# RG-LRU, sample HGRN and the memory's keys and values: three stages made one

## The diff under test

The three stages become one, which stands between the sample attentions and the trunk. The PSUM banks are shared out by hand: banks 0 to 3 hold first the memory's turned tokens and then RG-LRU's gates; banks 5 to 7 hold first HGRN's scores and sums and then the memory's products. Each engine has one fixed order for the three parts, below. The arithmetic is the same. In the cut diff `take_rows`, `mix`, `take_rates`, `cube`, `gate_inputs`, `gelu`, `one_less` and `scan` are the blocks of RG-LRU's VectorE program, in the order in which the kernel before has them, and `memory_normed`, `memory_turned`, `memory_out`, `turn_memory`, `sample_scores`, `sample_values` and `sample_sums` those of the other two stages, each under a name.

```diff
-def stage_lru(nc, I, O, S, K):
+def stage_small(nc, I, O, S, K):
...
+        p = r.ps("p", [P, 8, 512])
+        p_g, p_t, p_f = p[:, 0:4, :], p[:, 4, 0:256], p[:, 4, 0:256]
+        m_p_turn, m_p_z, m_p_k = p[:, 0:4, :].rearrange("p (t g) n -> p t (g n)", t=MT), p[:, 5:7, :], p[:, 7, :]
+        p_a, s_p_t, p_u = [p[:, 5, :], p[:, 6, :]], p[:, 7, :], p[:, 5:7, :]
+        p_i, p_j, p_r = p[:, 4, 256:256 + 2 * TS], p[:, 4, 320:320 + 2 * TS], p[:, 4, 384:384 + 2 * TS]
...
+            for n, row in enumerate((R_HQ, R_HF, R_HG)):
+                for c in range(2):
+                    sp.dma_start(z[:, n, c, :], S["feat"][row + c * P:row + (c + 1) * P, L:T]).then_inc(s_loaded, 16)
...
             for c in range(2):
                 f = slice(R_UX + c * P, R_UX + (c + 1) * P)
                 sp.dma_start(xs[:, c, :, 3:], S["feat"][f, L:T].rearrange("p (b t) -> p b t", t=NT)).then_inc(xs_loaded[c], 16)
                 sp.dma_start(xp[:, c, 3:3 + L], S["feat"][f, 0:L]).then_inc(x_loaded[c], 16)
+                if c == 0:
+                    sp.dma_start(m_x[:], I["mem_prompt"].rearrange("(t p) d -> p t d", p=P)).then_inc(mx_loaded, 16)
+                    sp.dma_start(m_gain[:], I["g_mem"].rearrange("(c p) -> p c", p=P),
+                                 allow_slow_non_contiguous=True).then_inc(mx_loaded, 16)
             for c in range(2):
                 sp.dma_start(gate[:, c, :], S["feat"][R_UG + c * P:R_UG + (c + 1) * P, :]).then_inc(g_loaded[c], 16)
+            sp.dma_start(m_w[:], I["xa_wkv"].rearrange("(c p) n -> p c n", p=P)).then_inc(mw_loaded, 16)
+            sp.wait_ge(s_done, 1)
             for c in range(2):
-                sp.wait_ge(y_done, c + 1)
-                sp.dma_start(S["group"][G_LRU + c * P:G_LRU + (c + 1) * P, :], th[:, c, :]).then_inc(stored, 16)
-            sp.wait_ge(stored, 16 * 6)
+                sp.dma_start(state[1][c], st[:, c]).then_inc(stored, 16)
+            sp.wait_ge(s_done, 2)
+            for c in range(2):
+                sp.dma_start(S["group"][G_HGRN + c * P:G_HGRN + (c + 1) * P, L:T], o[:, c, :]).then_inc(stored, 16)
+            sp.wait_ge(y_done, 1)
+            sp.dma_start(S["group"][G_LRU:G_LRU + P, :], th[:, 0, :]).then_inc(stored, 16)
+            sp.wait_ge(m_out, 2)
+            sp.dma_start(O["xa_kv_p"].rearrange("(t p) n -> p t n", p=P), m_z[:]).then_inc(stored, 16)
+            sp.dma_start(S["xa_k"].rearrange("(c p) m -> p c m", p=P), m_kT[:]).then_inc(stored, 16)
+            sp.wait_ge(y_done, 2)
+            sp.dma_start(S["group"][G_LRU + P:G_LRU + 2 * P, :], th[:, 1, :]).then_inc(stored, 16)
+            sp.wait_ge(stored, 16 * 12)
...
+            def lru_gate(c, k, g):
+                n = (c * NP_ + k) * 2 + g
+                if n == 0:
+                    pe.wait_ge(w_loaded, 128)
+                    pe.wait_ge(m_hT_done, MT)
+                if (k, g) == (0, 0):
+                    pe.wait_ge(mixed, c + 1)
+                if n >= 4:
+                    pe.wait_ge(gate_out, n - 3)
+                mm(p_g[:, n % 4, 0:NCOL], wa[:, g, c, :], u[:, c, k * NCOL:(k + 1) * NCOL], start=True, stop=True).then_inc(gated, 1)
...
+            def memory_z(t, c):
+                if (t, c) == (0, 0):
+                    pe.wait_ge(mw_loaded, 16)
+                    pe.wait_ge(s_done, 1)
+                last = mm(m_p_z[:, t, :], m_hT[:, c, t * P:(t + 1) * P], m_w[:, c, :], start=(c == 0), stop=(c == KC - 1))
+                if (t, c) == (MT - 1, KC - 1):
+                    last.then_inc(m_mm, 1)
+
+            def memory_k():
+                for n in range(2):
+                    for c in range(KC):
+                        last = mm(m_p_k[:, n * MEM:(n + 1) * MEM], m_w[:, c, n * P:(n + 1) * P], m_hT[:, c, :], start=(c == 0),
+                                  stop=(c == KC - 1))
+                last.then_inc(m_mm, 1)
...
+            turn_rows()
+            sample_scores()
+            turn_memory()
+            for n in range(NH):
+                sample_values(n)
+            sample_sums()
+            for k in range(NP_):
+                for g in range(2):
+                    lru_gate(0, k, g)
+            for k in range(NP_):
+                for g in range(2):
+                    lru_gate(1, k, g)
+            for t in range(MT):
+                for c in range(KC):
+                    memory_z(t, c)
+            memory_k()
+            turn_final()
...
+            def gates_of(c):
                 for k in range(NP_):
-                    for dst, v in ((a, 1), (inp, 2)):
+                    for g, (dst, v) in enumerate(((a, 1), (inp, 2))):
+                        n = (c * NP_ + k) * 2 + g
                         act.wait_ge(gated, n + 1)
                         s.activation(dst[:, c, k * NCOL:(k + 1) * NCOL], p_g[:, n % 4, 0:NCOL], ACT.Sigmoid,
                                      bias=cols[:, c, R_VEC + v:R_VEC + v + 1]).then_inc(gate_out, 1)
-                        n += 1
-                act.wait_ge(gate_out, n)
+                act.wait_ge(gate_out, 2 * NP_ * (c + 1))
                 act.wait_ge(rates, 1)
                 s.activation(th[:, c, :], a[:, c, :], ACT.Tanh, scale=rate["neg"][:, c:c + 1]).then_inc(tanh_done, 1)
                 act.wait_ge(cubed, c + 1)
                 s.activation(h[:, c, :], h[:, c, :], ACT.Sigmoid, scale=1.5957691216057308).then_inc(sig_done, 1)
-            act.wait_ge(tanh_done, 2)
-            for c in range(2):
+
+            def powers(c):
+                act.wait_ge(tanh_done, c + 1)
                 step(s.activation(a2[:, c, :], a[:, c, :], ACT.Exp, scale=rate["twice"][:, c:c + 1]))
                 s.activation(a[:, c, :], a[:, c, :], ACT.Exp, scale=rate["log"][:, c:c + 1]).then_inc(exp_done, 1)
+
+            act.wait_ge(lam_ready, 1)
+            step(s.activation(rate["exp"][:], rate["abs"][:], ACT.Exp, scale=-1.0))
+            s.activation(rate["ln"][:], rate["exp"][:], ACT.Ln, bias=1.0).then_inc(ln_done, 1)
+            s_step = gates_act()
+            act.wait_ge(to_act, 1)
+            s_step(s.activation(ex[:], ex[:], ACT.Abs))
+            s.activation(eb[:], gb[:], ACT.Exp)
+            s_step(s.activation(ex[:], ex[:], ACT.Exp, scale=-1.0))
+            act.sem_inc(from_act, 1)
+            m_step = Steps(act, m_rstd)
+            act.wait_ge(mx_loaded, 32)
+            for t in range(MT):
+                m_step(s.activation(m_squares[:], m_x[:, t, :], ACT.Square, accum_out=m_ss[:, t:t + 1]))
+            m_step(s.activation(m_ss[:], m_ss[:], ACT.Ln, scale=1.0 / D, bias=K["eps"][:]))
+            m_step(s.activation(m_ss[:], m_ss[:], ACT.Exp, scale=-0.5))
+            for c in range(2):
+                act.wait_ge(g_loaded[c], 16)
+                s.activation(h[:, c, :], gate[:, c, :], ACT.Square, scale=0.044715 ** 0.5).then_inc(squared, 1)
+            act.wait_ge(from_pe, 3)
+            s_step(s.activation(eb[:], p_r.rearrange("p (c t) -> p c t", c=2), ACT.Ln, scale=1.0 / HD, bias=K["eps"][:]))
+            s_step(s.activation(eb[:], eb[:], ACT.Exp, scale=-0.5))
+            act.sem_inc(from_act, 1)
+            gates_of(0)
+            gates_of(1)
+            powers(0)
+            powers(1)
...
+            take_rows()
+
+            s_step = gates_dve()
...
+            s_step(v.tensor_copy(ke[:, NL], kj))
+            dve.sem_inc(to_pe, 1)
+            take_rates()
+            last = eb[:].rearrange("p c (b t) -> p c b t", t=NT)[:, :, :, NT - 1]
+            s_step(v.tensor_tensor(std[:], st[:], bc(last, 3, HD), ALU.mult))
+            dve.wait_ge(from_pe, 1)
             for n in range(2):
+                v.tensor_tensor(am[:, 2 * n:2 * n + 2], p_a[n][0:TS, 0:2 * (NL + 1) * TS].rearrange(
+                    "p (h l t) -> p h l t", h=2, t=TS), bc(mask[:], 1, 2), ALU.mult)
+            s_step(v.tensor_copy(kdT[:], s_p_t[0:TS, 0:2 * P]))
+            dve.sem_inc(to_pe, 1)
+
+            memory_normed()
+            mix(0)
+            memory_turned()
+            dve.wait_ge(from_pe, 2)
+            s_step(v.tensor_copy(oi[:], p_i.rearrange("p (c t) -> p c t", c=2)))
+            s_step(v.tensor_tensor(o[:], p_j.rearrange("p (c t) -> p c t", c=2), oi[:], ALU.add))
+            s_step(v.tensor_tensor(sq[:], o[:], o[:], ALU.mult))
+            dve.sem_inc(to_pe, 1)
+            s_step(v.tensor_tensor(st[:], std[:], p_u.rearrange("p c (b v) -> p c b v", v=HD), ALU.add))
+            dve.sem_inc(s_done, 1)
+            mix(1)
+            for c in range(2):
+                cube(c)
+            for c in range(2):
+                gate_inputs(c)
+                gelu(c)
+            one_less(0)
+            dve.wait_ge(from_act, 2)
+            s_step(v.tensor_tensor(o[:], o[:], eb[:], ALU.mult))
+            s_step(v.tensor_tensor(o[:], o[:], z[:, 2], ALU.mult))
+            dve.sem_inc(s_done, 1)
+            one_less(1)
+            scan(0)
+            memory_out()
+            scan(1)
...
```

(202 more changed lines are left out.)

166 lines of the change are left out of this document (removed).

## The program it belongs to

```python
# RG-LRU: 256 channels, prompt and sample tokens (2,080 columns)
u = conv_b + sum(xp[:, j:j + L] * cw[j] for j in range(4))
r = sigmoid(block_diag(u, wa) + ba);  i = sigmoid(block_diag(u, wx) + bx)
log_a = -8 * r * softplus(-lam)
a = exp(log_a)
b = sqrt(-expm1(2 * log_a)) * (i * u)
h = scan(h[t] = a[t] * h[t-1] + b[t])
y = h * gelu(gate)

# sample HGRN: 4 heads, 8 states of 64 x 64 per head, 4 new tokens each
o, S = _gla_chunked(q, k, v, log_f, S0)        # chunk of 4 tokens
o = rms(o) * gain * silu(g)

# memory: 256 tokens
kv = rms(mem, g_mem) @ xa_wkv                   # 1024 x 512
```

## Baseline

| | |
|---|---|
| time, median of 3 | 4425.86 us |
| time of the profiled execution | 4429.56 us, span 4427.9 us |
| TensorE busy | 3722.9 us (84%) |
| VectorE busy | 2011.1 us (45%) |
| ScalarE busy | 1550.4 us (35%) |
| mean granted clock of TensorE | 0.89 |

### One profiled run, no edit

How to read it: one execution, slowest core, us unless ns; L and a number is a source line. 1 busy time by engine, 2 the same in 40 slices (tenths; PEclk the granted TensorE clock), 3 DMA queues, 4 the chain that set the end, 5 groups by cost and what they waited for, 6 DMA issues and landing times. The chain is left out here.

```text
span 4427.9 us, 51847 instructions
## 1 busy us (share of the span) xinstructions
PE 3722.9 (84%) x19476; PEld 2802.9 (63%) x19476; DVE 2011.1 (45%) x3145; ACT 1550.4 (35%) x2565; POOL 563.2 (13%) x858
## 2 busy tenths in 40 slices
PE   8999965899997465386748998479999999999997
PEld 6778852555564454152336886368788788788775
DVE  4122134877764776431325665233443443443333
ACT  3122123344444454221214554023432442343242
POOL 2001001354556000112000000000000000000000
PEclk9999975999999677675868999589999999999998
DMA  4223222211111001454133431243333333333222
GB/s 150 88 93 115 90 60 51 70 46 30 44 30 63 13 25 56 153 186 144 56 100 111 130 101 62 69 125 98 122 123 95 109 130 103 110 114 95 77 77 78
DMA packets 286012, 397.67 MB, mean 90 GB/s; under 512 B 51347, under 2 KB 189890, under 8 KB 284306
## 3 DMA queue, kind: packets, MB, share of 16 engines
q1 hardware_dynamic: 246854, 288.35, 21.2%
q0 software_dynamic: 29664, 100.59, 6.7%
q10 hardware_dynamic: 9248, 5.46, 0.4%
HBM read 324.49 MB, written 71.92 MB: 90 GB/s over the span
## 5 line engine op out<-in xcount | busy, mean ns | idle before, releaser
L2705 DVE TENSOR_TENSOR ff_wl<-ff_w_raw,ff_w 128x2048 fp32r<-128x2048 f32 x128 | 293.5, 2293 | 309.5 <-ACT ff_w L2593 308.6
L2497 PE MATMUL ff_p<-ff_h,ff_wl 128*128 128x512 f32 x1024 | 402.7, 393 | 25.5 <-DVE ff_wl L2705 18.0
L2558 PE MATMUL ff_p<-ff_w,ff_yl 128*128 128x512 f32 x1024 | 404.0, 394 | 11.2 <-DVE ff_yl L2715 9.6
L2558 PE MATMUL ff_p<-ff_wl,ff_yh 128*128 128x512 f32 x1024 | 400.5, 391 | 0.0
L2558 PE MATMUL ff_p<-ff_w,ff_yh 128*128 128x512 f32 x1024 | 400.5, 391 | 0.0
L2497 PE MATMUL ff_p<-ff_h,ff_w 128*128 128x512 f32 x1024 | 400.4, 391 | 0.0
L2497 PE MATMUL ff_p<-ff_hl,ff_w 128*128 128x512 f32 x1024 | 400.4, 391 | 0.0
L1490 ACT ACTIVATE att_e<-att_p 128x512 f32<-128x512 f32 (+3 forms) x432 | 205.4, 509 | 309.4 <-PE att_p L1378 307.1
L2593 ACT ACTIVATE ff_w<-ff_w_raw 128x2048 fp32r<-128x2048 f32 x128 | 244.6, 1911 | 150.2 <-PE ff_p L2558 113.0
L1542 DVE TENSOR_REDUCE att_mx<-att_p 128x1 f32<-128x512 f32 (+3 forms) x432 | 230.0, 572 | 85.2 <-PE att_p L1409 60.5
L2715 DVE TENSOR_TENSOR ff_yl<-ff_y,ff_yh 128x512 fp32r<-128x512 f32 x256 | 171.4, 689 | 199.6 <-ACT ff_yh L2607 199.6
(11 more groups left out here) (754 smaller groups left out, 7572.8 us busy)
## 6 DMA issues: line engine op xcount, KB each, us to landing
ff_w_raw<-in_w_ff SPq DMA_DIRECT2D x128, 1024.0 KB, 5.4
att_raw<-scratch_feat SPq DMA_DIRECT2D x72, 256.0 KB, 4.1
scratch_feat<-proj_f SPq DMA_DIRECT2D x68, 256.0 KB, 2.0
smp_fox_kv<-in_cache_fox_kv SPq DMA_DIRECT2D x64, 256.0 KB, 5.4
smp_fox_kv<-in_cache_fox_kv POOLq DMA_DIRECT2D x64, 256.0 KB, 5.8
proj_w_raw<-in_w_in POOLq DMA_DIRECT2D x24, 512.0 KB, 4.0
trunk_raw<-scratch_group SPq DMA_DIRECT2D x16, 768.0 KB, 4.5
proj_w_raw<-in_w_in POOLq DMA_DIRECT2D x40, 256.0 KB, 3.9
```

What stands on the lines that cost most here:

```text
L2497: last = mm(p[:, bank, :], lhs(a, c), b[:, c, :], start=(c == 0 and a is wl), stop=(c == KC - 1 and a is w and b is h))
L2558: last = mm(bank, a[:, v % NY, cols], b[:, U % 2, o:o + 512], start=(q == 0 and s == 0 and a is yl), stop=(q == UB - 1 and s == 3 and a is ...
L2705: v_.tensor_tensor(wl[:, U % 2, :], w_raw[:, U % 2, :], w[:, U % 2, :].bitcast(F32), ALU.subtract).then_inc(w_lo, 1)
```

## Expected

VectorE's busy time, 77.4 us, was the floor; idle terms of 8, 7, 13 and 5 us made about 110 us instead of 175.3, saving 65: 4361 us expected, 4338 to 4386 eight times in ten.

## Measured

The edit saved 1.3% of the run time.

The kernel after takes 4362.52 us (median of 4 runs, 4359.35 to 4377.73), beside 4425.32 us for the kernel before on the same chip. The ratio is 0.9872, 95% interval 0.9845 to 0.99: faster by 62.8 us. The prediction was 4361 us.

The account below looks back on a forecast made before the run.

Parts of the forecast that it names:

- The floor: Merged stage: VectorE's busy time, 77.4 us, bounds it from below; ScalarE's 50.1 and TensorE's 62.5 us fit beneath.
- First loads: Start of the merged stage: about 8 us on top of VectorE's busy time for the first loads.
- The sample matmuls: Sample HGRN: VectorE, after one conv mix and the memory's copies, still waits 7 us for TensorE's small matmuls.
- The gates: Ahead of RG-LRU's scans: 13 us while both gate halves pass through ScalarE, with table loads and square roots.
- The end: End of the merged stage: 5 us for the last store and barrier.
- The way to a slower kernel: Fixed orders keep nearly all 175 us, 7 MB of loads delay gates, trunk starts at lower clock: about 4440 us; chance 0.02.

## Looking back

### Why the prediction was right

The main cause is that VectorE no longer waits out HGRN's and the memory's work on other engines. One stage of 109.1 us replaces three that took 175.3 us from first load to first load, and the kernel became faster by 62.8 us (4425.32 to 4362.52). VectorE's busy time in these parts stayed at 77 us, and its idle time fell from 97.9 to 32.0 us. Run in serial order inside the same merged stage, the three parts took 148.3 us and the kernel 4396.17 us. So the interleaved order is worth 39.2 us of the stage, and merging as such 27.0 us. By an estimate from the traces about 4.8 of the 39.2 us are not overlap but the clock that TensorE was granted in the two orders, which the prediction did not foresee: the sample matmuls took 2.7 us less in the merged order (12.9 for 15.6), and the memory's first products 2.1 us more in the serial one (16.14 for 14.00). With RG-LRU only moved behind the sample attentions and nothing merged, the kernel took 4426.23 us: the place alone gives nothing.

- **The floor.** The prediction took VectorE's busy time in the three stages, 77.4 us, as the floor of the merged stage, and added four idle terms of VectorE. The floor measured 77.06 us. That ScalarE and TensorE fit beneath held too: 47.78 and 58.12 us busy in that stretch.
- **First loads.** 8 us were estimated for the wait for them. VectorE idles 3.23 us until the parameter rows are turned and 5.12 us for HGRN's loads: 8.35 us. The Trainium skill, DMA: Bandwidth & Descriptors, section "Rules for kernel authors", says to issue a DMA early and wait on its semaphore late. The trace agrees: the old stage of the memory did nothing for 12.8 us until its tokens, gains and weights had all come; now ScalarE waits for the tokens and gains alone, the tokens were asked for at 2124.36 us and used at 2136.89, when HGRN's gates were done, and no engine waited for them.
- **The sample matmuls.** 7 us were estimated for VectorE's wait for HGRN's small matmuls, after one convolution mix and the memory's copies; it was 4.19 us. Before, these matmuls took 15.6 us at a granted clock of 0.50. After, the memory's turns (its transposes on TensorE) stand just ahead of them, and the first 3.6 us ran at a granted clock of 0.97, so that they were done 12.9 us after their start. At the time of before the wait would have been about 6.9 us, an estimate from these rows (4.19 + 2.7): the term was too large by the clock.
- **The gates.** 13 us were estimated for VectorE's waits on ScalarE, which makes the gates, ahead of the scans. They are 2.60 + 1.56 + 3.07 + 1.20 + 0.93 = 9.36 us. The term was 3.6 us too large, and the trace of before could have told: the same five waits were 2.82 + 1.56 + 3.06 + 1.60 + 0.92 = 9.96 us there. Two of the waits (3.07 and 0.93 us) are for work of ScalarE that stands behind a load of its function table, 1.28 us each. The Trainium skill, ScalarE: Activation LUTs, section "What ACT_TABLE_LOAD costs", gives about 1283 ns for the load, which the trace bears out, and about 1380 ns of drain besides, which this trace does not show: at 2186.65 us the load begins 0.02 us after the activation before it ends, and the next activation begins at 2187.94.
- **The end.** 5 us were estimated for the last store and barrier; it took 4.27 us (2221.12 to 2225.39).
- **What the sum left out.** The idle terms above come to 26.2 us, and with the floor to 103.2 us. The other 5.9 us of 109.1 are hand-overs between VectorE and ScalarE in HGRN's gates (waits of 0.37, 1.40 and 1.00 us) and short gaps between small operations. The two terms that were too large by 6.4 us hid it; the saving of 65 us came out at 66.2 by errors that cancel.
- **The way to a slower kernel.** The fear was that fixed orders would keep nearly all 175 us, that 7 MB of loads would delay the gates, and that TensorE would enter the trunk at the lower clock. The first is real in kind: the serial order gives up 39.2 us. The loads cost ScalarE one wait of 0.91 us for a gate half, off the path; HGRN's first operation came 9.9 us after the stage's first load, 8.6 us before, and that is inside the first-load term. The trunk's first 16.6 us ran at a granted clock of 0.50, but so did its first 17.0 us before, so nothing was lost there.

The two parts were not hidden equally. With the memory kept as its own stage the kernel took 4405.42 us: the memory needs 47.1 us alone and added only 3.5 us to the merged stage, since its loads, turns and products run beside other work. That is even less than the 5.69 us that it keeps VectorE busy; the sample matmuls, for which VectorE waits, took 2.7 us less with the turns ahead of them. With HGRN kept apart the kernel took 4391.74 us: HGRN needs 46.9 us alone and still added 21.0 us. Of these, 13.5 us are VectorE's own work, which raises the floor, and 7.5 us are idle time. That this idle time is there because HGRN's chain of small steps heads the order and RG-LRU's first mix waits behind it is argued; no run put a mix ahead of the chain.

### What to carry to other kernels

Stages that follow one another and do not need each other's results are worth merging when one is full on one engine and the others mostly wait: take the full engine's busy time as the floor and add only the waits that the new order leaves on that engine. The order mattered more than the merge here (39.2 against 27.0 us): put work of another part between handing something to an engine and reading it back. Count for each part what it adds to the full engine (13.5 of HGRN's 21.0 us here); its loads and its work on other engines can vanish, as the memory's did. Before estimating a wait, look for the same wait in the trace of before: the gates' waits stood there at 9.96 us and came out at 9.36.

### What the runs showed that was not expected

The sample matmuls ran at another clock once the memory's turns stood ahead of them. Windows of the kernel after: the memory's turns, then the sample matmuls in two parts.

```profile
2142.70:2146.30 3.60, 3.60 (x16) 3.27 (x16) 3.56 (x5) 1.91 (x1) 0.00 (x0) 0.50 1.02 382
2146.30:2149.90 3.60, 3.60 (x47) 2.95 (x46) 3.53 (x3) 0.00 (x0) 0.00 (x0) 0.97 0.32 118
2149.90:2159.30 9.40, 9.33 (x52) 5.26 (x50) 5.05 (x7) 0.00 (x0) 0.00 (x0) 0.50 0.00 0
```

The same sample matmuls with the memory as its own stage, so that no turns stand ahead of them:

```profile
2136.00:2151.90 15.90, 15.59 (x96) 10.24 (x96) 9.52 (x11) 0.00 (x0) 0.00 (x0) 0.50 0.00 1
```

Behind the turns (busy 3.60 of 3.60 us) the granted clock was 0.97 of full speed, all but the 2.4 GHz level; during the small matmuls it fell back to 0.50, the 1.2 GHz level, though TensorE was busy 9.33 of 9.40 us. Without turns ahead it was 0.50 throughout, although busy 15.59 of 15.90 us. So in these rows a TensorE that was busy throughout was not thereby at its faster level, and with the turns ahead the same matmuls took about 2.7 us less (15.6 - 12.9).

What stands just ahead does not settle it alone. The memory's products followed the same turns, with the same wait of 1.32 us for VectorE, in the kernel before and in the serial order. A window of these products in the kernel before:

```profile
2265.40:2279.30 13.90, 13.90 (x33) 6.25 (x34) 0.00 (x0) 0.00 (x0) 0.00 (x0) 1.00 0.00 1
```

The same in the serial order, the first group in two parts:

```profile
2162.20:2164.50 2.30, 2.28 (x3) 1.18 (x4) 0.00 (x0) 0.00 (x0) 0.00 (x0) 0.50 0.00 0
2164.50:2178.20 13.70, 13.70 (x30) 5.80 (x29) 0.00 (x0) 0.00 (x0) 0.00 (x0) 0.92 0.00 0
```

Before, they ran at a granted clock of 1.00; in the serial order the first group (32 matmuls) began at the lower level and took 16.14 us where it had taken 14.00. Why the two differ stays open.
